# Low rank projection on four column groups, value copies on ScalarE, another order at the end of the mixer

### What is the reference?

```python
proj = h @ w_in
q, k, v, g, lr_f, lr_b, cb, cc, ch = jnp.split(proj, SPLIT_IDX, axis=-1)   # lr_f, lr_b: 16 columns each
...
la_f = heads(jax.nn.log_sigmoid((lr_f @ w_decay[0] + b_decay[0]).astype(jnp.float32)) / GLA_TAU, GLA_DK)
la_b = heads(jax.nn.log_sigmoid((lr_b @ w_decay[1] + b_decay[1]).astype(jnp.float32)) / GLA_TAU, GLA_DK)
o_f, s_f = gla_chunked(qh, kh, vh, la_f, s0_f.astype(jnp.float32))
...
o = o_f + fl(o_b)                                                   # (B,H,L,DV)
o = o * lax.rsqrt(jnp.mean(o * o, axis=-1, keepdims=True) + EPS)
o = jnp.transpose(o, (0, 2, 1, 3)).reshape(b, l, GLA_WIDTH) * gla_norm.astype(jnp.float32)
o_gla = (o * jax.nn.silu(g.astype(jnp.float32))).astype(h.dtype)
...
return jnp.concatenate([o_gla, o_conv], axis=-1) @ w_out, s_f, s_b
```

### What does the change do?

The low rank projection writes its eight partial products over the input channels to four groups of 32 PSUM partitions, two each, and the copy and the next matmul take all 128 partitions, with the decay weights repeated four times, so that the second matmul sums the groups. All value copies go to ScalarE. In the output projection the two last heads are summed last. In the head norm each exponential follows its logarithm at once, and the last product is VectorE's for the last block. Around it, five filler units instead of none are kept back in the last three chunks, and four instead of three follow the last norm's matmuls.

```diff
--- before.py
+++ after.py
@@ -174,7 +174,7 @@
     wlr_d = dram("w_lr", [128, 256])
     wg_d = dram("w_g", [4, 128, 1024])
     wcv_d = dram("w_cv", [12, 128, 1024])
-    wdec_d = dram("w_decay", [32, 512])
+    wdec_d = dram("w_decay", [128, 512])
     wout_d = dram("w_out", [4, 128, 2048])
     xs_d = dram("xspill", [2, 128, 4096], kind="Internal")
     y_d = dram("y", [8, 128, T], kind="ExternalOutput")
@@ -192,7 +192,7 @@
         onesB = sb("onesB", [128, 128], BF16)
         maskFB = sb("mask", [128, 256], F32)
         s0sb = sb("s0sb", [128, 4, 128], F32)
-        Wd = sb("Wd", [32, 4, 128], BF16)
+        Wd = sb("Wd", [128, 4, 128], BF16)
         ea = sb("ea", [128, 2, 2, 16], F32)
         eaF = sb("eaF", [128, 2, 2, 16], F32)
         scB = sb("scB", [128, 8], BF16)
@@ -697,11 +697,12 @@
             b = rbank()
             w3 = wlrA.rearrange("p (k f) -> p k f", f=32)
             for kc in range(8):
-                mm(ps[0:32, b, :], w3[:, kc, :], hv(kc, blk), kc == 0, kc == 7, [t_wlr, t_h[kc][blk]], [t_ps[b]])
+                g = kc % 4
+                mm(ps[g * 32:(g + 1) * 32, b, :], w3[:, kc, :], hv(kc, blk), kc < 4, kc >= 4, [t_wlr, t_h[kc][blk]], [t_ps[b]])
             lo = O_LR + (blk % 2) * KB
             t_lr = P.alloc("lr%d" % blk, lo, KB)
             lr = bf(lo, 512)
-            cp("act", lr[0:32, :], ps[0:32, b, :], [t_ps[b]], [t_lr])
+            cp("act", lr, ps[:, b, :], [t_ps[b]], [t_lr])
 
             wv3 = wvA.rearrange("p (k f) -> p k f", f=512)
 
@@ -712,7 +713,7 @@
                     mm(ps[:, b, :], hv(kc, blk)[:, cc * 128:(cc + 1) * 128], wv3[:, kc, :], kc == 0, kc == 7,
                        [t_wv, t_h[kc][blk]], [t_ps[b]])
                 t_vt[c] = P.alloc("vt%d" % c, O_VT + c * KB, KB)
-                cp("dve" if cc % 2 else "act", vview(c), ps[:, b, :], [t_ps[b]], [t_vt[c]])
+                cp("act", vview(c), ps[:, b, :], [t_ps[b]], [t_vt[c]])
                 tick(1)
 
             v_unit(0)
@@ -724,7 +725,7 @@
             for p in range(2):
                 for dr in range(2):
                     i = p * 2 + dr
-                    mm(ps[:, 4 + i, :], Wd[:, dr * 2 + p, :], lr[0:32, :], True, True, [t_Wd, t_lr], [t_ps[4 + i]])
+                    mm(ps[:, 4 + i, :], Wd[:, dr * 2 + p, :], lr, True, True, [t_Wd, t_lr], [t_ps[4 + i]])
             for p in range(2):
                 for dr in range(2):
                     i = p * 2 + dr
@@ -887,12 +888,12 @@
         def wout_unit(blk, d, b):
             w, t_w = woA[d // 2]
             w3 = w.rearrange("p (k f) -> p k f", f=256)
-            for kk in range(8):
+            for i, kk in enumerate((0, 1, 4, 5, 6, 7, 2, 3)):
                 if kk < 4:
                     r, t_r = sgv(kk, blk), t_mix[(kk, blk)]
                 else:
                     r, t_r = bf(cm_off(kk - 4, blk), 512), t_cm[(kk - 4, blk)]
-                mm(ps[:, b, :], w3[:, kk, (d % 2) * 128:(d % 2 + 1) * 128], r, kk == 0, kk == 7, [t_w, t_r], [t_ps[b]])
+                mm(ps[:, b, :], w3[:, kk, (d % 2) * 128:(d % 2 + 1) * 128], r, i == 0, i == 7, [t_w, t_r], [t_ps[b]])
             stt(xv(d, blk), ps[:, b, :], modT[:, 40 + d:41 + d], xv(d, blk), ALU.mult, ALU.add,
                 [t_ps[b], t_mod[20 + d // 2], t_x[d][blk]], [t_x[d][blk]])
 
@@ -1039,20 +1040,19 @@
                     r = f32(O_RS + hh * 2 * KB, 512)
                     t_r = P.alloc("rs%d" % hh, O_RS + hh * 2 * KB, 2 * KB)
                     act(r, ps[:, bs[hh], :], AF.Ln, [t_ps[bs[hh]]], [t_r], scale=1.0 / 128, bias=EPS)
+                    act(r, r, AF.Exp, [t_r], [t_r], scale=-0.5)
                     rs.append((r, t_r))
-                for r, t_r in rs:
-                    act(r, r, AF.Exp, [t_r], [t_r], scale=-0.5)
                 for hh in range(2):
                     o, t_o = st[hh][0], st[hh][1]
                     r, t_r = rs[hh]
                     hg = p * 2 + hh
                     t_s = t_sg[(hg, blk)]
-                    tt("pool", sgv(hg, blk), o, r, ALU.mult, [t_o, t_r], [t_s])
+                    tt("dve" if p == 1 and blk == 3 else "pool", sgv(hg, blk), o, r, ALU.mult, [t_o, t_r], [t_s])
                     t_mix[(hg, blk)] = t_s
 
             scores(0)
             for c in range(16):
-                filler(rates[c // 4], keep if c < 13 else 0)
+                filler(rates[c // 4], keep if c < 13 else min(keep, 5))
                 while deferred and deferred[0][0] <= c:
                     onorm_b(*deferred.pop(0)[1])
                 if c + 1 < 16:
@@ -1077,7 +1077,7 @@
         chain(1, 1.0)
         dfr, ob = core(1, [1.3, 1.3, 1.3, 1.3])
         assert len(fill) <= 8, len(fill)
-        while len(fill) > 3:
+        while len(fill) > 4:
             fill.pop(0)()
             unit_done()
         for _, a in dfr:
@@ -1262,7 +1262,7 @@
         "w_g": panels(w_in[:, 1024:1536], 128),
         "w_lr": panels(w_in[:, 1536:1568], 32)[0],
         "w_cv": np.ascontiguousarray(cvp[[x for j in range(4) for x in (4 + j, 8 + j, j)]]),
-        "w_decay": np.ascontiguousarray(wdz.reshape(32, 512)),
+        "w_decay": np.ascontiguousarray(np.tile(wdz.reshape(32, 512), (4, 1))),
         "w_out": panels(f(inp["w_out"])[0], 256),
         "w2_ffn1": f(inp["w2_ffn1"])[0], "w2_ffn2": f(inp["w2_ffn2"])[0],
     }
```

### What did one profiled run look like?

One profiled execution on the slowest core, in us unless ns is written; L12 is line 12 of the kernel. 1 busy time (PEld: TensorE's weight loads), 2 busy tenths in 40 slices (PEclk: granted clock), 3 DMA queues, 4 the chain that ended last, 5 costly groups with the idle time before them and its releaser, 6 DMA issues.

```text
span 1326.7 us, 18904 instructions; the slowest of 8 cores (1319.0 to 1326.7 us)
## 1 busy us (share of the span) xinstructions
PE 1249.9 (94%) x6524; PEld 575.5 (43%) x6648; DVE 523.0 (39%) x810; ACT 394.7 (30%) x639; POOL 183.2 (14%) x300
## 2 busy tenths in 40 slices
PE   2679999999999999999999999999999999999996
PEld 1234444444444444344444434444444444444444
DVE  2134234211242344566467656522143121432456
ACT  3265100111001245556544326621100111001344
POOL 3012000100001011121434322310001000000000
PEclk9989999999999999989999989999999999999999
DMA  9982734547726210010412213712313211020113
GB/s 178 222 188 34 125 64 75 86 77 111 114 48 93 68 71 10 1 33 1 96 21 49 93 32 96 127 33 38 59 32 54 43 33 32 1 48 1 64 64 127
DMA packets 34988, 90.95 MB, mean 69 GB/s; under 512 B 4016, under 2 KB 10576, under 8 KB 32720
## 3 DMA queue, kind: packets, MB, share of 16 engines
q0 software_dynamic: 21792, 62.01, 28.5%
q1 hardware_dynamic: 13104, 27.73, 6.1%
HBM read 137.04 MB, written 14.68 MB: 114 GB/s over the span
## 4 chain that ended last, share of the span: by engine, by line
PE 87%; DMA 5%; DVE 2%; issue 2%; ACT 2%; POOL 1%; DVEq 0%; ACTq 0%; POOLq 0%
PE ps L235 87%; DMA sb_arena<-w_ffn 4%; DVE sb_arena L263 1%; ACT sb_arena L248 1%; DMA sb_arena<-w_ada 1%; DVE sb_arena L252 1%; POOL sb_arena L232 1%; ACT L248 0%; POOL sb_arena L259 0%; PE ps L239 0%; POOL sb_arena L252 0%; DVEq L141 0%; ACTq L141 0%; DVEq L1207 0%; POOLq L141 0%
## 5 line engine op out<-in xcount | busy, mean ns | idle before, releaser
L235 PE MATMUL ps<-sb_arena 128*128 128x512 bf16 (+5 forms) x5719 | 1196.5, 366 | 33.2 <-DVE sb_arena L252 5.4
L235 PEld LDWEIGHTS ps<-sb_arena 128*128 128x128 bf16 (+2 forms) x5840 | 539.0, 98 | 681.5 <-issue 72.9
L248 ACT ACTIVATE sb_arena<-ps 128x512 f32<-128x512 f32 (+3 forms) x273 | 161.3, 599 | 707.1 <-PE ps L235 699.0
L252 DVE TENSOR_TENSOR sb_arena<-sb_arena,ps 128x512 bf16<-128x512 f32 (+1 forms) x208 | 143.0, 688 | 480.0 <-PE ps L235 434.2
L263 DVE SCALAR_TENSOR_TENSOR sb_arena<-ps,sb_der,sb_arena 128x512 f32<-128x512 f32 (+1 forms) x200 | 145.2, 729 | 151.8 <-PE ps L235 151.8
L248 ACT ACTIVATE sb_arena<-sb_arena 128x512 bf16<-128x512 f32 (+4 forms) x193 | 122.9, 661 | 82.7 <-DVE sb_arena L263 62.1
L232 POOL DMA_DIRECT2D sb_arena<-w_ffn x88 | 47.2, 546 | 416.5 <-PE ps L235 386.4
L252 DVE TENSOR_TENSOR sb_arena<-sb_arena 128x512 f32<-128x512 f32 x96 | 64.7, 716 | 47.5 <-ACT sb_arena L248 46.9
L259 POOL TENSOR_SCALAR sb_arena<-sb_arena,sb_der,sb_modT 128x512 bf16<-128x512 f32 x44 | 40.8, 928 | 251.0 <-DVE sb_arena L252 242.7
L263 DVE SCALAR_TENSOR_TENSOR sb_arena<-sb_arena,sb_vec 128x512 f32<-128x512 f32 (+1 forms) x72 | 51.6, 736 | 23.0 <-ACT sb_arena L248 19.3
L248 ACT ACTIVATE sb_arena<-sb_arena,sb_modT,sb_der 128x512 bf16<-128x512 f32 x48 | 39.0, 813 | 59.7 <-DVE sb_arena L252 45.4
(11 more groups left out here) (40 smaller groups left out, 165.9 us busy)
## 6 DMA issues: line engine op xcount, KB each, us to landing
sb_arena<-w_ffn POOLq DMA_DIRECT2D x44, 512.0 KB, 8.9
sb_arena<-w_ada POOLq DMA_DIRECT2D x36, 512.0 KB, 9.4
sb_arena<-w_ffn POOLq DMA_DIRECT2D x44, 256.0 KB, 9.3
sb_arena<-x SPq DMA_DIRECT2D x8, 1024.0 KB, 12.9
y<-sb_arena SPq DMA_DIRECT2D x24, 256.0 KB, 2.3
xspill<-sb_arena SPq DMA_DIRECT2D x4, 1024.0 KB, 4.2
sb_arena<-xspill SPq DMA_DIRECT2D x4, 1024.0 KB, 6.6
sb_arena<-w_cv POOLq DMA_DIRECT2D x12, 256.0 KB, 7.2
```

What stands on the lines that cost most here:

```text
L235: return P.add("pe", lambda e: e.matmul(out, lhsT, rhs, start=start, stop=stop), reads=flat(reads), writes=flat(writes))
L248: return P.add("act", lambda e: e.activation(out=out, in_=in_, func=func, **kw), reads=flat(reads), writes=flat(writes))
L252: return P.add(eng, lambda e: e.tensor_tensor(out=out, in0=in0, in1=in1, op=op), reads=flat(reads), writes=flat(writes))
```

### How fast was the old version?

| | |
|---|---|
| median of the runs | 1327.88 us |
| the profiled execution | 1328.26 us |
| its span, slowest core (core 2) | 1326.7 us |
| spans of the eight cores | 1319.0 to 1326.7 us |
| mean granted TensorE clock, by core | 0.986 to 0.991 |
| TensorE busy | 1249.9 us, 94% |
| VectorE / ScalarE / GpSimd busy | 523.0 / 394.7 / 183.2 us |

### What was predicted before the run?

It took TensorE, busy nearly all the time from the mixer's projections to its output projection, as the bound: 4.2 us from the blocks plus 1.4 from the head norm, 5.6 us, gives 1322.3 us, 1318.5 to 1326.5 in 8 of 10 cases.

### Faster or slower?

Change in run time: -0.46%.

The changed kernel takes 1323.23 us (median of seven runs) beside 1328.31 us for the kernel before on the same chip. The ratio is 0.9954, with a 95% interval of 0.9942 to 0.9966: faster, by about 6 us. Two of the seven runs, in which one die ran at a lower clock, are left out of the ratio; the other five lie between 1321.28 and 1323.28 us, their median at 1322.71 us.

What follows compares the result with a forecast made beforehand.

Steps and rivals of the forecast that it cites:

- the largest term: Low rank projection on four column groups: about 0.6 us per block instead of 1.9, 5.2 us at most over four blocks.
- Block 1 will give most of its share back: Block 1: TensorE, done earlier, just waits longer for ScalarE's late low rank copy, keeping perhaps 0.3 us of 1.3.
- The step that failed there: Block 1: moving value copies off VectorE brings the norm and low rank copy chain forward by perhaps 0.3 us.
- The term for the head norm: Last head norm: TensorE's 1.6 us wait for GpSimd's products goes, less some tenths, a gain of 1.4 us.
- some tenths: Last chunks: loss from filler units taken out of them, set against the 1.6 us wait removed at the last head norm.
- The sum: Whole kernel: 4.2 us from the blocks plus 1.4 us from the head norm, 5.6 us, giving 1322.3 us.
- The strongest case for slower: Every block: extra ScalarE copies delay the decay chain, stalls lower the clock, ending near 1330 us; slower given 0.06.

### Why was the prediction right, and where its reasons were not?

The main cause of the gain is the low rank projection on four column groups. With it alone the kernel took 1322.73 us beside 1328.8 us, a ratio of 0.9957 where the whole change has 0.9954: it is all of the measured gain, within the intervals. A block below is one of the core's four stretches of 512 tokens, counted from its low rank projection to the next one's; times of a block or stretch are at full clock where nothing else is said.

- The forecast was 1322.3 us, between 1318.5 and 1326.5; the median is 1323.23 us. It held the time, and the largest term was sized nearly right: 1.3 us in each block that does not wait. The step from the low rank weights to the next ones fell from 1.83 us (546.12 to 547.95 us on the core of the profile before) to 0.54 us (549.91 to 550.45 after), 1.29 us. The timeline of the weight loads, before and then after:

```profile
546.12 1.41 PEld L235 LDWEIGHTS ps<-sb_arena 128*32 128x32 bf16 x8 [0.42 <-issue]
547.95 1.41 PEld L235 LDWEIGHTS ps<-sb_arena 128*128 128x128 bf16 x8 [0.42 <-issue]
```

```profile
549.91 0.12 PEld L235 LDWEIGHTS ps<-sb_arena 128*32 128x32 bf16 x8 [0.42 <-issue]
550.45 1.41 PEld L235 LDWEIGHTS ps<-sb_arena 128*128 128x128 bf16 x8 [0.42 <-issue]
```

  The forecast was drawn from the state products on two groups of 64 columns, at 37 ns each where a quarter of a full-width matmul is 56. Four groups gave 1.83 / 0.54 = 3.4. The Trainium skill ("TensorE: Matmul & The Clock Gate", Measured speedup vs the span model) has 2.38 for three column groups at 512 moving columns; the trace agrees with it in kind, four groups being measured here.

- Each of those blocks fell by 1.5 us, 0.2 more than forecast. The rest is the decay matmul that follows, which now has 128 rows of weights instead of 32. The timeline before and then after, from the last values ahead of it to the first ones behind it:

```profile
551.42 1.89 PE L235 MATMUL ps<-sb_arena 128*128 128x512 bf16 x8
...
553.24 1.03 PE L235 MATMUL ps<-sb_arena,sb_Wd 32*128 32x512 bf16 x4
...
554.21 15.92 PE L235 MATMUL ps<-sb_arena 128*128 128x512 bf16 x70
```

```profile
553.92 1.89 PE L235 MATMUL ps<-sb_arena 128*128 128x512 bf16 x8
...
555.65 1.03 PE L235 MATMUL ps<-sb_arena,sb_Wd 128*128 128x512 bf16 x4
...
556.51 1.67 PE L235 MATMUL ps<-sb_arena 128*128 128x512 bf16 x7
```

  From start to start it is 554.21 - 551.42 = 2.79 us before and 556.51 - 553.92 = 2.59 us after. The Trainium skill ("TensorEngine Tiling (Array Packing)", Tiling Modes, Key Properties) says that a change of the tiling mode drains TensorE; the 0.2 us fit with that, but no run here tested the cause.

- "Block 1 will give most of its share back" was right in its mechanism. TensorE's wait for ScalarE's copy of the low rank result grew from 2.0 to 3.6 us, and block 1 takes 19.95 us where it took 19.88. What holds that copy is the order of work on ScalarE and VectorE: ahead of it ScalarE waits 2.66 us to apply a slice of the last block's norm, for a product that VectorE makes only behind its evictions of block 0's queries and keys. With four slices of that norm moved out of block 0's queries and keys, and nothing else altered in the changed kernel, block 1 took 16.22 us, the wait vanished, and the kernel took 1317.23 us.

- The step that failed there was the claim that taking value copies off VectorE brings that chain forward by 0.3 us. They set it back: with the four groups alone, VectorE still making half of the copies, block 1 took 19.67 us, and 19.95 us with all on ScalarE, the engine for which TensorE waits there. In the other blocks, which have no such wait, the two kernels take the same. The Trainium skill ("TensorEngine Tiling (Array Packing)", Performance Considerations, PSUM Bottleneck) advises both engines for evacuation, and this case agrees, by 0.28 us.

- The term for the head norm, 1.4 us, had the wrong place. It put the two waits for GpSimd, 2.2 us, at the last block's norm. The timeline before has them at block 2's, in the last chunks of heads 2 and 3, and at the last block's product no wait at all:

```profile
781.88 0.59 PE L235 MATMUL ps<-sb_arena 128*128 128x512 bf16 x1 [1.61 <-POOL sb_arena L252]
...
783.11 6.52 PE L235 MATMUL ps<-sb_arena 128*128 128x512 bf16 x25 [0.64 <-POOL sb_arena L252]
...
796.80 0.59 PE L235 MATMUL ps<-sb_arena,sb_onesB 128*128 128x512 bf16 x2
...
797.23 7.07 PE L235 MATMUL ps<-sb_arena 128*128 128x512 bf16 x31
799.13 2.51 POOL L252 TENSOR_TENSOR sb_arena<-sb_arena 128x512 bf16<-128x512 f32 x2 [16.17 <-ACT sb_arena L248]
```

  GpSimd's last two products, from 799.13 on, run under 7.07 us of matmuls. So VectorE's product and the fourth unit had no wait to remove. What shortened the wait was the order of the output projection, which applies to block 2's units too: with it beside the four groups, and without the rest, the first of the two waits fell from 1.61 to 0.75 us and the kernel took 1319.92 us. At full clock the stretch around these waits, from late in the scores and outputs of heads 2 and 3 to the beginning of block 3's output projection, takes 41.2 us before, 40.57 us with the whole change, and 40.35 us with groups and order and without the rest. With the whole change one wait for GpSimd is left, and one for VectorE's masked scores of the last chunk is new:

```profile
780.78 6.10 PE L235 MATMUL ps<-sb_arena 128*128 128x512 bf16 x41 [1.30 <-POOL sb_arena L252]
...
787.40 0.70 PE L235 MATMUL ps<-sb_arena 128*128 128x128 bf16 x6 [0.52 <-DVE sb_arena L252]
```

  1.30 + 0.52 us against 0.75 + 0.85 with groups and order is the 0.22 us by which the whole change is longer there. The new wait is of the size of the "some tenths" that the forecast allowed for units taken out of the last chunks; no run changed these units alone.

- The sum came out near the time partly by chance. At full clock the four blocks, the stretch with the scores and outputs of heads 0 and 1, and the stretch around the waits for GpSimd add up to -1.50 + 0.07 - 1.49 - 1.49 + 0.38 - 0.63 = -4.66 us, where the forecast had 5.6. The ratio says about 6.1. Most of the rest is clock: that last stretch takes 42.6 us on average over the cores before and 40.6 after, where at full clock it differs by 0.63 us, and block 1 takes 21.5 us on average before and 21.0 after, where at full clock it grew by 0.07. With these two averages the stages add up to 6.6 us, and the mean span of the eight cores fell by 6.5 (1323.0 to 1316.5). A wait ahead of a spell of lower clock costs more than its own length, and the forecast's sum counted waits at their length alone. So the term for the head norm was more than twice the 0.63 us that came of it, and a gain of clock that stands nowhere in the sum made up for it.

- The strongest case for slower (new waits in every block from the extra copies) did not come: blocks 2 and 3 kept their full 1.5 us.

- Two side effects were not forecast. The stretch with the scores and outputs of heads 0 and 1 takes 56.35 us where it took 55.97, in the two kernels that have each exponential right behind its logarithm (the changed one, also with the norm slices moved), and 55.97 in the three that have not (the one before, the groups alone, groups and order). That order is the only changed part that runs there, but it was not tried by itself. And groups and order alone (0.9935, 0.992 to 0.9949) are faster than the whole change (0.9954, 0.9942 to 0.9966) by their ratios, though the intervals overlap a little. At full clock the stages named here agree with it: the whole change is 0.28 us longer in block 1, 0.38 us with heads 0 and 1, and 0.22 us at the end.

### What carries over to other kernels?

Matmuls with 32 output columns and a long sum are worth spreading over four column groups when the next matmul can sum the groups for nothing: eight of them went from 1.83 to 0.54 us. A saving on the busiest engine is only kept where that engine does not wait right behind it; look for the wait that ends last there, follow it back through the in-order engines, and move what stands in their way (four norm slices here: 3.7 us of block time). And ask of every wait in a list at what time it stands before giving it to a piece of code: here two waits for GpSimd belonged to another block than the one that the change was written around.

### What did the runs show of the hardware that was not expected?

Waits of TensorE of 0.75 to 3.6 us were followed on some cores by stretches in which the granted clock was 1.2 GHz, and on others of the same run not: in the window of 566 to 582 us after the change, five cores have 0.89 and three have 1.00, with the same 3.6 us wait. A longer wait did not lose more: behind the 2.0 us wait of the kernel before, block 1 took 23.1 to 23.2 us on four cores against 19.88 at full clock, and behind the 3.6 us wait after the change 21.6 us on five cores against 19.95. The Trainium skill ("TensorE: Matmul & The Clock Gate", Part 1) describes a clock that halves after idle time, with a run-variable phase; the differing cores fit with that. Since the metric is the slowest core, such waits cost about their own length plus what the unlucky cores lose: in the window of 764 to 792 us, with a first wait for GpSimd of 1.61 us, the granted clock was below 1.00 on six cores of the kernel before and on all eight with the four groups alone; with a wait of 1.30 us on four cores after the change and on none with the norm slices moved; and with a first wait of 0.75 us, groups and order, on two. The counts are of one profiled execution each, and the same wait gave different ones.
